# TensorE signals that weights have been read with its last matmul instead of a drain

## The diff under test

Every `nc.tensor.drain()` that only signalled that weights had been read, or that a product in the experts' stage was done, goes. SyncE, ScalarE and VectorE wait instead for the count of the last matmul that reads the weights: `proj`, `o_mm`, `f_mm`, `u_h`, `u_y`, `e_w1_done`, `e_w3_done` and `e_down`. The separate counts `used` and `e_*_free` go too. The products and their order stay.

```diff
     def freed(self, name):
         before = self.chunks[name][2]
-        return None if before is None else (self.used, before)
+        return None if before is None else self.read[before]
...
+    for n, (_, chunk, _, _) in enumerate(plan):
+        ring.read[chunk] = (S["proj"], n + 1)
...
             mm.then_inc(S["proj"], 1)
-            if n + 1 == len(plan) or plan[n + 1][1] != chunk:
-                nc.tensor.drain().then_inc(ring.used, 1)
...
                     mm.then_inc(S["o_mm"], 1)
-                    if n % 4 == 3:
-                        nc.tensor.drain().then_inc(ring.used, 1)
...
-                        if x or not ahead:
-                            mm.then_inc(S[f"e_{w}_free"], G)
-                        nc.tensor.drain().then_inc(S[f"e_{w}_done"], 1)
+                        mm.then_inc(S[f"e_{w}_done"], 1)
...
-                    mm.then_inc(S["e_down_free"], G)
-                    nc.tensor.drain().then_inc(S["e_down"], 1)
+                    mm.then_inc(S["e_down"], 1)
...
+    for chunk, key in last.items():
+        ring.read[chunk] = (S["f_mm"], F.n[key] + 1)
...
             mm.then_inc(S["f_mm"], 1)
-        nc.tensor.drain().then_inc(ring.used, 1)
...
                     for x in range(2):
-                        sp.wait_ge(ring.used, it * 4 + (used0 + x + 1))
+                        sp.wait_ge(S["u_h"], it * 8 + (4 * x + 4))
...
                     for x in range(2):
-                        sp.wait_ge(ring.used, it * 4 + (used0 + 2 * x + 3))
+                        sp.wait_ge(S["u_y"], it * 16 + (8 * x + 8))
...
                         mm.then_inc(S["u_h"], 1)
...
-                    nc.tensor.drain().then_inc(ring.used, 1)
...
                         mm.then_inc(S["u_y"], 1)
-                    nc.tensor.drain().then_inc(ring.used, 1)
```

More of the change, by code:

```diff
@@ L38, with __init__ @@
 class WeightRing:
-    def __init__(self, loaded, used):
-        self.loaded, self.used = loaded, used
+    def __init__(self, loaded):
+        self.loaded = loaded
         self.in_slot = [0] * SLOTS
@@ L45, in __init__ @@
         self.chunks = {}
-        self.n = 0
+        self.read = {}
     def add(self, name, slot, dmas=1):
@@ L50, in add @@
         self.in_slot[slot] += 16 * dmas
-        self.chunks[name] = (slot, self.in_slot[slot], None if before is None else before + 1)
-        self.last_in_slot[slot] = self.n
-        self.n += 1
+        self.chunks[name] = (slot, self.in_slot[slot], before)
+        self.last_in_slot[slot] = name
     def arrived(self, name):
@@ L1099, in _ @@
                     assert ring.chunks[f"out{c}"][0] == slot
-                    sp.wait_ge(ring.used, ring.last_in_slot[slot] + 1)
+                    sp.wait_ge(S["o_mm"], 4 * c + 4)
                     up(slot)
@@ L1372, in experts_in, with w1 @@
                     return [sp.value_load(m.table[0:1, bass.ds(i * G + (j - G), 1)], min_val=0, max_val=EXPERTS - 1) for j in range(G)]
-                def w1(ids, uses):
-                    sp.wait_ge(S["e_w1_free"], uses * G)
+                def w1(ids, done):
+                    sp.wait_ge(S["e_w1_done"], done)
                     for j in range(G):
@@ L1379, in w3 @@
                 def w3(ids, i):
-                    sp.wait_ge(S["e_w3_free"], i * G)
+                    sp.wait_ge(S["e_w3_done"], i)
                     for j in range(G):
@@ L1384, in down @@
                 def down(ids, i):
-                    sp.wait_ge(S["e_down_free"], i * G)
+                    sp.wait_ge(S["e_down"], i)
                     for j in range(G):
@@ L1401, in _ @@
                 w3(third, 3)
-                w1(experts_in(4), 2)
+                w1(experts_in(4), 3)
                 down(third, 3)
@@ L1407, in _ @@
                     down(ids, g + 1)
-                    w1(experts_in(g + 2), g)
+                    w1(experts_in(g + 2), g + 2)
                 last = experts_in(n + 1)
@@ L1411, in _ @@
                 down(last, n + 1)
-                sp.wait_ge(S["e_w3_free"], n * G + 2 * G)
+                sp.wait_ge(S["e_w3_done"], n + 2)
                 load_ahead(nc, m, A, l * -1 + (DEPTH - 1))
@@ L1496, in _ @@
                     pool.sem_clear(S[name])
-                for signal in ring.loaded + [ring.used]:
+                for signal in ring.loaded:
                     pool.sem_clear(signal)
@@ L1639 @@
 o_mm o_added n1_centred n1_mean n1_squares n1_var n1_rstd n1_scaled n1_done r_logitT r_logitT_sb r_logit r_exp_in r_exp r_masks r_rows r_rows_sb r_counts r_ranks r_nb r_starts r_ended r_spread r_token_row r_table
-e_w1_ahead e_w1_free e_w3_free e_down_free e_w1_in e_w3_in e_down_in
+e_w1_ahead e_w1_in e_w3_in e_down_in
 e_sel e_gather0 e_gather1 e_hs0 e_hs1 e_w1_done e_w3_done e_sil e_hid e_turn e_hidT e_down e_y e_y_free e_back e_part n2_ready n2_centred n2_mean n2_squares n2_var n2_rstd n2_scaled n2_done""".split()
@@ L1716, in _ @@
                     nc.vector.tensor_copy(m.hT[:, k, :], m.ps[k % 4][:, 0:T]).then_inc(copied, 1)
-        ring = m.ring = WeightRing([sem(f"loaded{i}") for i in range(SLOTS)], sem("used"))
+        ring = m.ring = WeightRing([sem(f"loaded{i}") for i in range(SLOTS)])
         for name, slot in CHUNK_SLOTS:
@@ L1892, in weights2 @@
             items.append((name, dmas))
-    m.used_before_mlp = CHUNKS2.index("mu0")
     m.mlp_slots = [[ring.chunks[f"{kind}{x}"][0] for x in range(2)] for kind in ("mu", "md")]
@@ L1999, in products @@
     MOST = (0, 1)
+    last = {"kv0": ("mk", 3), "kv1": ("mv", 1), "nkw": ("vwg", 1), "gqk": ("gqk", 3), "q": ("q", 3), "nkv": ("vs", 1), "cmp0": ("cmp", 0), "cmp1": ("cmp", 1),
+            "gv": ("gv", 1), "gr": ("gr", 3), "mq": ("mq", 3), "br1": ("branch", 1, 7), "br2": ("branch", 2, 7), "br0": ("branch", 0, 7), "wo0": ("wo", 3), "wo1": ("wo", 7)}
+    last.update({f"mg{2 * b + x}": ("gate", b, 4 * x + 3) for b in range(3) for x in range(2)})
+    for chunk, key in last.items():
+        ring.read[chunk] = (S["f_mm"], F.n[key] + 1)
     def taken(pe, key):
@@ L2130, in on_tensor @@
                 by_feature(("gate", b, n), weights(f"mg{2 * b + n // 4}"), n % 4 * P)
-                if n == 3:
-                    nc.tensor.drain().then_inc(ring.used, 1)
                 yield F.start(("branch", b, n))
@@ L2136, in on_tensor @@
                 branch(b, n, weights(f"br{b}", 4))
-            nc.tensor.drain().then_inc(ring.used, 2)
         for n in range(KT):
@@ L3013, in mlp2 @@
     PAIRS = HIDDEN // 1024
-    used0 = m.used_before_mlp
     up_slot, down_slot = m.mlp_slots
@@ L3036, in _ @@
                     for x in range(2):
-                        sp.wait_ge(ring.used, it * 4 + (used0 + x + 1))
+                        sp.wait_ge(S["u_h"], it * 8 + (4 * x + 4))
                         sp.dma_start(W[:, up_slot[x], :].rearrange("p (k n) -> p k n", k=KT), w_up[l, it * 2 + (2 + x), :, :, :]).then_inc(ring.loaded[up_slot[x]], 16)
                     for x in range(2):
-                        sp.wait_ge(ring.used, it * 4 + (used0 + 2 * x + 3))
+                        sp.wait_ge(S["u_y"], it * 16 + (8 * x + 8))
                         sp.dma_start(W[:, down_slot[x], :].rearrange("p (k n) -> p k n", k=4), w_down[l, it * 2 + (2 + x), :, :, :]).then_inc(ring.loaded[down_slot[x]], 16)
                 for x in range(2):
-                    sp.wait_ge(ring.used, used0 + 4 * (PAIRS - 1) + 2 * x)
+                    sp.wait_ge(S["u_h"], (PAIRS - 1) * 8 + (4 * x + 4))
                     load_memory_weights(nc, m, A, l * -1 + (DEPTH - 1), x, up_slot[x])
@@ L3241, in second_block @@
         loaded = [sem(f"loaded2_{i}") for i in range(SLOTS)]
-        used = sem("used2")
         with nc.Fori(0, DEPTH) as l:
-            ring = m.ring = WeightRing(loaded, used)
+            ring = m.ring = WeightRing(loaded)
             loads = weights2(nc, m, l, A, ring)
@@ L3247, in second_block @@
             mlp2(nc, m, l, A, S)
-            clear(nc, [S[name] for name in SEMS2 if name not in MIXING2] + ring.loaded + [ring.used])
+            clear(nc, [S[name] for name in SEMS2 if name not in MIXING2] + ring.loaded)
         turned, copied, stored = sem("out_turned"), sem("out_copied"), sem("stored")
```

## What the kernel has to compute

```python
def first_block(x, meta_tokens, w_in, conv_w, a_log, dt_bias, dn_norm_g, w_out, ln1_g, ln1_b,
              w_grp, b_grp, w_rtr, b_rtr, w1, w3, w2, ln2_g, ln2_b):
    ...
    for l in range(DEPTH):
        proj = h @ w_in[l]
        ...
        mix = jnp.concatenate([o_dn, o_sa.astype(o_dn.dtype)], axis=-1) @ w_out[l]
        h = layer_norm(DEEPNORM_ALPHA * h + mix, ln1_g[l], ln1_b[l])
        ffn = hier_moe(h, w_grp[l], b_grp[l], w_rtr[l], b_rtr[l], w1[l], w3[l], w2[l])
        h = layer_norm(DEEPNORM_ALPHA * h + ffn, ln2_g[l], ln2_b[l])
    return h[:, N_META:]

def hier_moe(h, w_grp, b_grp, w_rtr, b_rtr, w1, w3, w2):
    ...
    hid = jax.nn.silu(jnp.einsum('td,edf->tef', t, w1)) * jnp.einsum('td,edf->tef', t, w3)
    y = jnp.einsum('tef,efd->td', hid * combine[..., None].astype(hid.dtype), w2)
    return y.reshape(bsz, seq, d)

def hybrid_layer(x, mem, positions, ln_mix, w_in, b_merge, nsa_q_norm, nsa_k_norm,
    ...
    merged = (gates[:, :, 0] * (o_nsa @ w_branch[0])
              + gates[:, :, 1] * (o_gla @ w_branch[1])
              + gates[:, :, 2] * (o_mem @ w_branch[2]))
    x = x + merged @ w_out
    h = rms_norm(x, ln_mlp)
    return x + jnp.square(jax.nn.relu(h @ w_up)) @ w_down
```

## Where the time went without the edit

| what | value |
|---|---|
| median of 3 runs | 2512.41 us (2512.3 to 2514.43) |
| span of the profiled execution | 2509.2 us |
| TensorE matmul busy | 2279.9 us (91%) |
| VectorE, ScalarE busy | 835.7 us (33%), 512.9 us (20%) |
| DMA | 426.67 MB, mean 170 GB/s |
| MLP up, L3057 | 1024 matmuls, 384 ns mean, 13.7 us idle before them |
| MLP down, L3074 | 1024 matmuls, 380 ns mean, 6.4 us idle before them |
| experts up, L1437 | 1792 matmuls, 418 ns mean, 27.0 us idle before them |

### Profiler output for the unedited kernel

One profiled execution on the slowest core, in us unless ns is written; L12 is line 12 of the kernel. 1 busy time (PEld: TensorE's weight loads), 2 busy tenths in 40 slices (PEclk: granted clock), 3 DMA queues, 4 the chain that ended last, 5 costly groups with the idle time before them and its releaser, 6 DMA issues. The chain is left out here.

```text
span 2509.2 us, 33994 instructions
## 1 busy us (share of the span) xinstructions
PE 2279.9 (91%) x12870; PEld 1711.5 (68%) x12870; DVE 835.7 (33%) x1877; ACT 512.9 (20%) x1174; POOL 53.8 (2%) x28
## 2 busy tenths in 40 slices
PE   7989899987999899988698999999999999999998
PEld 6766755544776666544475777788876577787887
DVE  3474243323366223323235332211123533321112
ACT  2222320002313420001422422010012242201000
POOL 0120000000021000000000000000000000000000
PEclk9999989998999998999899999999999999999999
DMA  7220339995222065998643143423345403443333
GB/s 224 79 86 34 154 163 381 424 425 176 104 86 77 1 268 232 425 425 359 203 141 103 46 156 101 169 101 134 140 150 134 143 34 134 122 147 135 134 134 117
DMA packets 165171, 426.67 MB, mean 170 GB/s; under 512 B 40409, under 2 KB 54294, under 8 KB 140454
## 3 DMA queue, kind: packets, MB, share of 16 engines
q1 hardware_dynamic: 165030, 424.80, 45.9%
HBM read 419.06 MB, written 1.05 MB: 167 GB/s over the span
## 5 line engine op out<-in xcount | busy, mean ns | idle before, releaser
L2065 PE MATMUL bank<-hT,W 128*128 128x256 f32 (+1 forms) x1440 | 329.7, 384 | 9.5 <-ACT b_gates L2207 5.9
L2065 PEld LDWEIGHTS bank<-hT,W 128*128 128x128 f32 (+1 forms) x1440 | 268.0, 190 | 57.0 <-issue 16.9
L260 PE MATMUL bank<-hT,W 128*128 128x272 f32 x928 | 239.9, 417 | 16.8 <-issue 11.6
L3057 PE MATMUL bank<-hT,W 128*128 128x256 f32 x1024 | 228.9, 384 | 13.7 <-DVEq L3116 6.7
L3074 PE MATMUL bank<-u_hid,W 128*128 128x256 f32 x1024 | 225.1, 380 | 6.4 <-issue 6.4
L260 PEld LDWEIGHTS bank<-hT,W 128*128 128x128 f32 x928 | 185.9, 203 | 63.0 <-issue 22.1
L3057 PEld LDWEIGHTS bank<-hT,W 128*128 128x128 f32 x1024 | 195.6, 192 | 46.7 <-issue 19.1
L3074 PEld LDWEIGHTS bank<-u_hid,W 128*128 128x128 f32 x1024 | 193.2, 190 | 38.3 <-issue 12.7
L1323 PE MATMUL bank<-e_sel,rowsH 128*128 128x128 f32 (+1 forms) x768 | 148.4, 327 | 5.3 <-issue 4.8
L1323 PEld LDWEIGHTS bank<-e_sel,rowsH 128*128 128x128 f32 (+1 forms) x768 | 113.2, 202 | 43.1 <-issue 17.2
L1437 PE MATMUL bank<-W,e_hs 128*32 128x256 f32 x1792 | 116.4, 418 | 27.0 <-DMA W<-in_w 20.0
(11 more groups left out here) (555 smaller groups left out, 2763.7 us busy)
## 6 DMA issues: line engine op xcount, KB each, us to landing
W<-in_w SPq DMA_DIRECT2D x112, 1024.0 KB, 16.3
W<-in_w_in SPq DMA_DIRECT2D x41, 2048.0 KB, 8.3
e_Wd<-in_w SPq DMA_DIRECT2D x64, 1024.0 KB, 11.9
W<-in_w_up SPq DMA_DIRECT2D x16, 2048.0 KB, 8.4
W<-in_w_down SPq DMA_DIRECT2D x16, 2048.0 KB, 8.0
W<-in_w_out SPq DMA_DIRECT2D x8, 2048.0 KB, 8.1
e_w_ahead<-in_w SPq DMA_DIRECT2D x16, 1024.0 KB, 14.9
W<-in_mem_w_kv SPq DMA_DIRECT2D x6, 2048.0 KB, 10.3
```

The lines of the kernel that those rows point to most:

```text
L260: mm = nc.tensor.matmul(bank[:, 0:T], w[:, k, c0:c0 + P], m.hT[:, k, :], **st)
L2065: mm = nc.tensor.matmul(o[0:n, 0:S2], w[:, k, a:a + n], m.hT[:, k, :], start=(k == 0), stop=(k == KT - 1))
L3057: mm = nc.tensor.matmul(ps[j][:, 0:S2], w[:, k, j * P:(j + 1) * P], m.hT[:, k, :], start=(k == 0), stop=(k == KT - 1))
```

## Measured

The kernel now needs 1.5% less time.

The changed kernel took 2476.01 us in the median (2474.51 to 2476.76), against 2512.36 us for the kernel before in the same runs: a ratio of 0.9853, with a 95% interval of 0.9839 to 0.9866. That is 36 us less.

A forecast was written before the change was run, and what follows sets the result against it. TensorE was taken to set the pace in the second block's MLP, DMA transfers in the experts; gains of 16, 11, 6 and 1 us, together 34 us, led to 2478 us, with a range of 2465 to 2493 us.

The forecast's parts named there:

- The sum of 34 us: Whole kernel: predicted gain from taking out 142 drains, 16 us MLP, 11 second block's mixing, 6 first block, 1 experts.
- MLP, 16 us predicted: Second block's MLP, 32 drains: 12.9 us idle in 29 places plus 29 times 0.16 us, less some 2 us.
- waits with register arithmetic: Inside an MLP chunk: four such waits lie between 64 matmuls one every 0.22 us, so they cost nothing.
- the cost of one drain: At an MLP chunk's end: a pause of 0.43 us plus about 0.16 us of lost overlap, both expected back.
- where the loop turns: MLP: the pause there is 0.73 us, of which perhaps 0.3 us stays without the drain.
- Second block's mixing, 11 us predicted: 40 drains at 0.42 us make 17 us; some hide behind other waits, so 11 us.
- First block's projections and output, 6 us predicted: 22 drains at 0.42 us, of which two thirds would be gained: 6 us.
- Experts, 1 us predicted: Experts, 48 drains: DMA fully busy at 425 GB/s, so freed time becomes longer waiting for transfers; 1 us at the ends.
- The way to a slower kernel: Second block: granted clock 0.97 instead of 1.00 over 1,400 us costs 42 us, giving 2520 us; slower by over 0.2%: chance 0.01.

## Looking back

### Why the prediction was right, and which of its terms were not

The predicted 2478 us, in a range of 2465 to 2493, held the measured 2476.01 us (2470.91 us when the changed kernel was run again), and the main cause was the one named: at each drain TensorE pauses, and the next chunk's matmuls start late. With all 142 drains put back without a signal, every other engine still released by the last matmul, the kernel took 2503.36 us, 32 us of the 41 us between the changed kernel (2470.91 us) and the kernel before (2512.36 us) in the same set of runs. Span times granted clock, which counts a microsecond at TensorE's lower clock as half a one, was 2402.0 us, as in the kernel before (2401.6 us), against 2358.3 us for the changed kernel. So the pause itself, and not the signal's source, carries most of the gain in time and all of it in that product. The sum of 34 us came out at 35.3 us in the two traces, of the kernel before and the changed one, only because errors in its terms cancelled: +7, -2, -12 and +9 us. That it was so close is luck.

- *MLP, 16 us predicted, 23.0 us gained.* The mechanism was right, and waits with register arithmetic cost nothing that shows: chunks now follow each other at 13.81 us without a gap. With the 32 drains put back alone, the kernel took 2488.37 us and the stages went from 226.0 and 224.3 us to 237.1 and 235.9 us. The term that was mis-sized is the cost of one drain, which was put at 0.43 us of idle time and 0.16 us of lost overlap. The distance between chunks fell from 14.51 to 13.81 us, by 0.70 us. The missing 0.1 us lies in the last matmul's recorded end: the 64 matmuls of a chunk lasted 14.08 us before and 13.98 us after, and the longest down product 478 ns before and 379 ns after. And nothing stays where the loop turns: 14.80 us became 13.81 us, though 0.3 us had been set aside for each turn.
- *Second block's mixing, 11 us predicted, 8.8 us gained.* Right in mechanism and nearly in size: the 40 drains put back alone cost 8.4 us in that stage. The second layer gained only 1.6 us: a part of it that took 124.6 us at a granted clock of 0.99 took 128.2 us at 0.95. In two other traces without these drains the layer took 393.9 and 394.7 us instead of 397.9 us, and against those the 40 drains cost some 11.5 us.
- *First block's projections and output, 6 us predicted, 6.2 us lost in the traces.* The output part gained 2.1 us. The step that failed is that a stretch with waits for VectorE and ScalarE would simply be shorter by two thirds of its pauses. Its length moves more from one execution to the next than a layer's nine drains cost at 0.70 us each. Without drains there, the first layer's stretch took 262.9, 264.6, 266.2, 272.2 and 272.4 us in five traces; with them 266.5, 268.2 and 272.6 us; the second layer's took 263.4 to 272.0 us without and 263.6 to 269.6 us with them. With the 22 drains of the projections and the output put back alone the kernel took 2474.92 us, not to be told from the changed kernel.
- *Experts, 1 us predicted, 9.7 us gained.* The step that failed is that the transfers set the stage from end to end. In its first 40 us they stand back for a while (241 and 166 GB/s from 386 to 398 us of the trace before, 417 to 429 GB/s from then to 569 us), and TensorE must free the slots: the second w3 load was issued some 3 us earlier after the change, 37.1 instead of 40.2 us into the stage. With all drains back it was issued after 40.4 us, and the stages took 227.0 and 226.4 us. With the experts' 48 drains alone put back (2470.18 us), the load was late again (39.3 and 39.1 us); 2 us came back in one layer, and none in the other, where the rest of the stage was 2 us shorter. From that load to the end the stage also became some 2 us shorter per layer with the change (187.4 to 185.7 us), which stays unexplained; so the 9.7 us are not all shown to be the pause.
- *The way to a slower kernel, a granted clock of 0.97 instead of 1.00 in the second block without pauses,* did not come. In the changed kernel's trace the granted clock there was 0.98 and 0.97 in the mixing, against 0.98 before, and 0.99 and 1.00 in the MLP, against 0.99. (The second block also takes 1,290 us and not 1,400, so the price would have been 39 us.) But it was no idle thought: stretches of the first block and of the second layer's mixing were several microseconds longer at a lower clock, though none of the gapless MLP.

The Trainium skill, "TensorE: Matmul & The Clock Gate", section "Step-by-step: what each phase is for", says that the emptying of the array after one matmul overlaps the filling by the next, which an isolated matmul can't hide. The traces agree that matmuls overlap: without a drain the next chunk starts 0.17 us before the recorded end of the last one. Which part of a drain's 0.70 us is the emptying, no run here separates. The same page, section "The mechanism", says that matmuls end in the order of issue, so that a count on the last one is enough. No run here tests that rule by itself.

What stays open: the kernel with all drains took 2503.36 us, 9 us less than the kernel before, with the same product and a clock of 0.9601 against 0.9564. A drain without a signal pauses slightly less than one that counts (0.39 against 0.43 us before the down products in the MLP). If that held for all 142, it would make some 6 us of the 9, an estimate from these two numbers; against the trace of the kernel before, the one with all drains back has stages shorter by 1.1 us in the MLP, 1.8 us in the second block's mixing and 1.9 us in the experts, about 0.04 us for each of their drains. But the product doesn't show it. Whether releasing the other engines by the matmul keeps the clock higher, or something else does, wasn't isolated.

### What to carry to other kernels

A drain that only carries a signal cost TensorE the pause and the overlap with the next matmul, 0.70 us each in the MLP; if the last matmul already raises a count, wait on that count. Price it by the distance between the starts of two full chunks, before and after the pause, rather than by the idle time in front of the next instruction: the idle time was 0.43 us of 0.70 us. And in a stage that transfers seem to set, look at its first turns separately, while the transfers don't yet run at full rate all the time; there, in this kernel, TensorE set when slots came free.

### What the runs showed of the hardware that was not expected

The same program met the same wait and was granted another clock after it. In two traces of the changed kernel TensorE waited for VectorE in the first layer for 2.67 and 2.68 us. The first trace, TensorE's timeline (start us, us, instruction, idle before):

```profile
110.04 0.27 PE L450 MATMUL bank<-k_ident,d 16*16 16x16 f32 x4 [2.67 <-DVEq L632]
...
110.35 1.12 PE L436 MATMUL bank<-k_ident,qkvT 128*128 128x128 f32 x4
...
113.03 5.68 PE L261 MATMUL bank<-hT,W 128*128 128x272 f32 x16
```

And the trace of the changed kernel when it was run again:

```profile
110.01 0.26 PE L450 MATMUL bank<-k_ident,d 16*16 16x16 f32 x4 [2.68 <-DVEq L632]
...
110.30 0.66 PE L436 MATMUL bank<-k_ident,qkvT 128*128 128x128 f32 x4
...
111.77 3.93 PE L261 MATMUL bank<-hT,W 128*128 128x272 f32 x16
```

The same sixteen matmuls of the projections took 5.68 us in one and 3.93 us in the other, with a granted clock of 0.83 and 1.00 in the stretch from 100 to 120 us. So in a stage with such waits one profile can't tell a change of a few microseconds from the clock's share. The Trainium skill, "TensorE: Matmul & The Clock Gate", section "What's actually happening", says that the number of slow matmuls at the start varies between runs of one kernel. These traces show such a difference in the middle of a kernel.

A drain without a signal paused TensorE slightly less: 0.39 us before the down products in the MLP, against 0.43 us for the drain that counts `used` up, and 0.25 against 0.29 us between the experts' products.
